# Gate projection units moved from the prompt attention into the sample attention, with packed K and V pages

## The chip, the cores and the metric

One core of a Trainium2 chip runs the whole program. The metric is the device time of one execution in microseconds (us), the median of the runs shown. TensorE (PE) has two clock levels here, 1.2 and 2.4 GHz; the profile gives the granted share, so 0.50 is the lower level and 1.00 the upper.

## The reference

One layer step for 1024 prompt tokens and 32 sample tokens (8 sequences of 4), model width 1024. One projection feeds an mLSTM branch (4 heads), a forgetting attention (8 heads of 64) and two gate fields `ga`, `gb` of 1024 columns each. Both branches are merged by the gates, and a SwiGLU FFN and a gated input embedding follow. What matters here:

```python
fq, fk, fv, f_lf ; ga, gb = parts of rmsnorm(x) @ w_in            # ga, gb: 2 x 1024 columns
# prompt: 8 heads, blocks of 128 queries
logits = q @ k.T * F_SCALE + f_cum[t] - f_cum[s], causal ; y = softmax(logits) @ v
# sample: 512 cached rows per sequence, in pages of 128
kp, vp, lfp = cache_k[page_table], cache_v[page_table], cache_logf[page_table]
f_past = cumsum(lfp) - sum(lfp) ; lp = q @ kp.T * F_SCALE + f_new - f_past
y = softmax([lp, ln]) @ [vp, v_new]
x = x + (sigmoid(ga) * (hm @ w_pa) + sigmoid(gb) * (y @ w_pb)) @ w_out
```

All is float32. Most products are done as three passes of a high and a low part (`fwh`/`fwl`, `acth`/`actl`, `pth`/`ptl`, `vh`/`vl`).

## The kernel before

The program is written by hand, an instruction stream for each engine. It has five phases. Every engine ends a phase with a drain that adds to `phase_done`, and begins the next one when all five have ended (`begin_phase`). Phase 1 projects k and v, phase 2 is the mLSTM branch, phase 3 the prompt attention, phase 4 the sample attention, phase 5 all from the merge to the end. The text calls the phases by these names.

**Gate units.** The gates are 16 blocks of 128 columns ("chunks", numbers from 16 on). For each, SP loads the weights into `fraw` (`load_chunk`), ACT makes `fwh` (`gate_high`), POOL makes `fwl` (`split_chunk`, line 813), PE makes three units of 24 products each (`gate_unit`, line 1797), one unit for each third of the 1056 columns of the tokens, ACT copies each unit from PSUM into `fout` (line 1180), and after the third it stores the chunk to `scratch_zT`. Two PSUM banks alternate, so PE can be two units ahead of ACT. A unit can be cut in two halves of 12 products. Before, all 16 chunks (96 halves) are PE's filling in the prompt attention: the table `FILL` says how many halves follow each of the 8 query blocks of each of the 8 heads, 12 to a head.

**Prompt attention, one head** (`i` is the query block). PE: `logits3(i)`, then `turn_p3(i-1)` (the transposes of the exponentials, line 1912), after `i` = 3, 5, 7 `values3` (line 1929), then the filling. The last block of a head is turned and its values are made in the next head, at `i` = 0 and 1. DVE: `bias3(i)` (a fused add and maximum, line 1491, and `nb`, line 1495), `low3(i-1)` (line 1500), and at four places `out3` (a reciprocal and a product, lines 1509 and 1510). ACT: `exp3(i)` (line 1155), `high3(i-1)` (line 1159), the copies of the gate units, and for the next head `high_qk` and `high_v`. POOL: the low parts `vl`, `fwl`, `qst` and `klo`. From `i` = 4 on the logits use one pair of PSUM banks, so `logits3(i+1)` waits for `nb` of block `i`; `turn_p3(i)` waits for `low3(i-1)`.

**Sample attention.** When all engines have ended phase 3, DVE builds the small operands, POOL issues 32 loads of forget rows (`lfT`, one per page, line 905), SP issues 32 K pages (`ktg`, line 718), then 32 V pages (`vpg`, line 723) of 256 KB each and then `XR` (line 724), the residual of 4224 KB that the merge adds to. DVE makes the running sum of the forget rows (line 1552) and sets `grp_done`. PE waits for it and then works two groups of four sequences: `logits4`, `turn_p4`, `values4` (32 products each for logits and values), `turn_out4`. ACT takes the exponentials (`exp4`), scales (`scale4`) and stores the result. At the start of the phase ACT also clears the semaphores that phase 5 uses again.

**Start of phase 5.** SP issues the first weights (`raw`), the attention result `yst`, the first two gate blocks, `mo5` and `hst5`, the third weights, and then one gate block for each finished output block (`load_gates`, line 741). ACT works in order: high parts of `yst`, sigmoids of gate blocks 0 and 1, of `mo5`, the squares of `hst5`, sigmoids 2 and 3, and then 12 logarithms (line 1258). After three output blocks PE makes 12 column sums (line 2065), of which all but the first four wait for these logarithms.

Of the kernel before, what the change touches and what calls it, by code (L numbers as in the profile page):

```python
# [48 lines left out]
def program(nc, a, o):  # L49

    ctx = ExitStack()
    with ctx:
# [138 lines left out]
        vl = take("vl", [P, NCH, P], F32R)  # L191
        yb = take("yb", [DH, SEQ])
# [15 lines left out]
        ktg = at("ktg", acts_base, [P, DB, PAGES, 4, PAGE])  # L208
        assert acts_base + DB * PAGES * W * 4 <= phase_base
        top[0] = phase_base  # L210
        vpg = take("vpg", [P, DB, PAGES, W])
        lfT = take("lfT", [DB * HF, PAGES * PAGE])
        lfc = take("lfc", [DB * HF, PAGES * PAGE])
        selF = take("selF", [DB * HF, DB, HF, DS])
# [14 lines left out]
        assert top[0] <= ROOM - KC * T * 4, top[0]  # L229
# [70 lines left out]
        def lg4_pair(g):  # L300
            return PAIR[2 - g]
# [118 lines left out]
        past = [x for x in made if x not in (phase_done, consts, dve_own, act_own, pool_own, pool_own2)]  # L420
# [5 lines left out]
        kpg_in = [sem("kpg_in0"), sem("kpg_in1")]  # L426
        vpg_in = [sem("vpg_in0"), sem("vpg_in1")]
# [109 lines left out]
        FILL = [[4, 1, 1, 1, 1, 1, 1, 2]] + [[1, 1, 1, 1, 2, 2, 2, 2]] * (HF - 1)  # L537
        assert all(sum(x) == 12 for x in FILL)

# [3 lines left out]
        def _(sp):  # L543
# [107 lines left out]
            def load_chunk3(g, j):  # L651
                load_chunk(4 + 3 * HM + 2 * g + j, OFF_GA + (2 * g + j) * P)
# [28 lines left out]
            load_chunk3(0, 0)  # L681
            load_chunk3(0, 1)
# [10 lines left out]
            load_row(0)  # L693
            for g in range(HF):
                if g + 1 < HF:
                    load_row(g + 1)
                    load_qk(g + 1)
                    load_chunk3(g + 1, 0)
                if g:
                    store_y(g - 1)  # L700
                if g + 1 < HF:
                    load_v(g + 1)
                    load_chunk3(g + 1, 1)
# [7 lines left out]
            sp.wait_ge(pt_in, 16)  # L711
# [3 lines left out]
            for b in range(DB):  # L715
                for i in range(PAGES):
                    page = sp.value_load(ptb[0:1, b * PAGES + i:b * PAGES + i + 1], min_val=0, max_val=NPOOL - 1)
                    sp.dma_start(ktg[:, b, i].rearrange("p c s -> p (c s)"),
                                 a["cache_kT"][bass.ds(page, 1)].rearrange("a p n -> p (a n)")).then_inc(kpg_in[b // GB], 16)
            for b in range(DB):  # L720
                for i in range(PAGES):
                    page = sp.value_load(ptb[0:1, b * PAGES + i:b * PAGES + i + 1], min_val=0, max_val=NPOOL - 1)
                    sp.dma_start(vpg[:, b, i, :], a["cache_v"][0][bass.ds(page, 1)].rearrange("a p h d -> p (a h d)")).then_inc(vpg_in[b // GB], 16)
            sp.dma_start(XR[:], a["xT"].rearrange("(k p) t -> p k t", p=P)).then_inc(xr_in, 16)
# [74 lines left out]
        def _(pool):  # L799
# [69 lines left out]
            def low_qk(g):  # L869

                pool.wait_ge(qk_hi, 2 * g + 1)
                if g:
                    pool.wait_ge(f_lo, 4 + 3 * HM + 2 * g + 1)
                else:
                    pool.wait_ge(consts, 4)
                nc.gpsimd.tensor_tensor(qst[DH:, g % 2], qd[DH:, :], qst[DH:, g % 2].bitcast(F32), ALU.subtract).then_inc(qk_lo, 1)
                pool.wait_ge(qk_hi, 2 * g + 2)
                pool.wait_ge(qk_lo, 2 * g + 1)
                nc.gpsimd.tensor_tensor(klo[:, g % 2], kd[:], khh[:, g % 2].bitcast(F32), ALU.subtract).then_inc(qk_lo, 1)

            low_qk(0)
            for g in range(HF):
                pool.wait_ge(v_hi, g + 1)
                nc.gpsimd.tensor_tensor(vl[:, :, 0:DH], v3[:], vh[:, :, 0:DH].bitcast(F32), ALU.subtract).then_inc(v_lo, 1)
                if g:
                    split_chunk(4 + 3 * HM + 2 * g + 1)
                if g + 1 < HF:
                    split_chunk(4 + 3 * HM + 2 * g + 2)
                    low_qk(g + 1)
# [11 lines left out]
            pool.wait_ge(pt_in, 16)  # L901
            for b in range(DB):
                for i in range(PAGES):
                    page = pool.value_load(ptb[0:1, b * PAGES + i:b * PAGES + i + 1], min_val=0, max_val=NPOOL - 1)
                    pool.dma_start(lfT[b * HF:(b + 1) * HF, i * PAGE:(i + 1) * PAGE],
                                   a["cache_lfT"][bass.ds(page, 1)].rearrange("a h s -> (a h) s")).then_inc(lfp_in, 16)
# [66 lines left out]
        def _(act):  # L973
# [200 lines left out]
            def gate_out3(g, f):  # L1174
                n, t = 4 + 3 * HM + 2 * g + f // 3, f % 3
                j, u = n % 2, 3 * n + t
                act.wait_ge(f_mm, u + 1)
                if t == 0:
                    act.wait_ge(f_st[j], 16 * (5 + g))
# [7 lines left out]
            for g in range(HF):  # L1187
                done, out = 0, 0
                for i in range(NCH):
# [5 lines left out]
                    if i == 1:  # L1195
                        high_v(g)
                        if g:
                            gate_high(4 + 3 * HM + 2 * g + 1)
# [984 lines left out]
```

## Time and profile before

| | us |
|---|---|
| median of 3 runs (2159.22 to 2162.84) | 2160.6 |
| the profiled execution | 2160.39 |
| its span, from the first to the last instruction | 2158.6 |
| PE busy in the span | 1972.4 (91%) |
| DVE, ACT, POOL busy | 872.4, 518.2, 553.4 |

Busy times overlap between engines. Two engines that are 40% and 91% busy can still wait for each other, so the share of the span says little about one phase: the phase has to be read from windows of it. The rows below do that. A row of a timeline gives the start, the duration, the engine, the line, the operation and what it writes and reads; in brackets how long the engine stood idle before it and what ended the wait.

### The profile page before, as it was taken

To read this page: it belongs to the slowest core of one execution; us is meant where nothing else is said; L and a number is where in the kernel's file an instruction comes from. 1 tells how busy PE (TensorE), PEld (TensorE's weight loads), DVE (VectorE), ACT (ScalarE), POOL (GpSimd) and SP (SyncE) were. 2 spreads that over 40 slices of the span, in tenths; PEclk is the share of its full clock that TensorE was granted. 3 is DMA by queue.
4 is the path that set the end of the run, shared out by engine and by line. 5 is a ranking of instruction groups with operands and counts; after the bars stand their busy time and mean duration, and the time that the engine had idled before them with its cause. 6 is when DMAs were issued, how large, how long until landed. Compare 5 with 4: busy or idle time off the path is not lost.

```text
span 2158.6 us, 30088 instructions
## 1 busy us (share of the span) xinstructions
PE 1972.4 (91%) x11813; PEld 1850.5 (86%) x11813; DVE 872.4 (40%) x1424; ACT 518.2 (24%) x852; POOL 553.4 (26%) x347
## 2 busy tenths in 40 slices
PE   5999999999899899366889999999999999999999
PEld 3777999998888888325879899999999999999899
DVE  3250135443555555212753242444244424442643
ACT  4421323333333333105322210001000100010611
POOL 2221211222122222212222332332233223321531
PEclk8999999998999999668989999999999999999999
DMA  5212532453333431377321121111111111120021
GB/s 164 75 40 83 151 111 91 130 156 112 92 80 97 111 84 50 117 251 258 110 79 39 58 60 39 39 49 48 39 39 49 48 39 39 50 68 24 28 83 44
DMA packets 182100, 179.22 MB, mean 83 GB/s; under 512 B 25642, under 2 KB 149614, under 8 KB 182018
## 3 DMA queue, kind: packets, MB, share of 16 engines
q1 hardware_dynamic: 163692, 156.00, 24.3%
q10 hardware_dynamic: 17302, 21.96, 2.9%
q8 instruction: 55, 0.90, 0.2%
q0 software_dynamic: 1024, 0.13, 0.0%
q14 instruction: 27, 0.22, 0.0%
HBM read 143.13 MB, written 34.94 MB: 82 GB/s over the span
## 4 chain that ended last, share of the span: by engine, by line
PE 74%; DVE 9%; issue 9%; ACT 5%; DMA 1%; POOL 1%; POOLq 1%; ACTq 0%; DVEq 0%; SPq 0%
PE pair L2035 24%; PE bank L2035 20%; PE bank L1797 11%; PE bank L1748 5%; PE pair L1929 3%; PE pair L1748 2%; DVE yb L1509 2%; DVE nb L1495 1%; ACT pth L1159 1%; ACT lg L1155 1%; DVE ptl L1500 1%; PE pair L1727 1%; DVE XR L1692 1%; PE pair L1809 1%; PE pair L1912 1%
## 5 line engine op out<-in xcount | busy, mean ns | idle before, releaser
L1797 PE MATMUL bank<-acth,fwh 128*128 128x352 f32 x768 | 265.3, 345 | 2.6 <-DVE nrow L1477 1.8
L1797 PE MATMUL bank<-actl,fwh 128*128 128x352 f32 x768 | 253.6, 330 | 0.0
L1797 PE MATMUL bank<-acth,fwl 128*128 128x352 f32 x768 | 253.6, 330 | 0.0
L2035 PE MATMUL bank<-acth,wha 128*128 128x352 f32 x640 | 211.6, 331 | 33.7 <-DVE actl L1578 18.9
L2035 PE MATMUL bank<-actl,wha 128*128 128x352 f32 x640 | 208.5, 326 | 0.0
L2035 PE MATMUL bank<-acth,wla 128*128 128x352 f32 x640 | 208.1, 325 | 0.0
L2035 PE MATMUL pair<-hh,whb 128*128 128x352 f32 x528 | 173.6, 329 | 25.0 <-DVE XR L1692 24.5
L813 POOL TENSOR_TENSOR fwl<-fraw,fwh 128x1024 fp32r<-128x1024 f32 x32 | 78.1, 2440 | 389.9 <-ACT fwh L1020 389.9
L919 POOL CAST wha<-raw 128x1024 fp32r<-128x1024 f32 x46 | 51.9, 1128 | 488.4 <-PE pair L2035 208.6
L2035 PE MATMUL pair<-hh,wlb 128*128 128x352 f32 x528 | 169.4, 321 | 0.0
L2035 PE MATMUL pair<-hl,whb 128*128 128x352 f32 x528 | 169.3, 321 | 0.0
L1692 DVE TENSOR_TENSOR XR<-XR,pair 128x352 f32<-128x352 f32 x264 | 133.8, 517 | 76.6 <-PE pair L2035 76.2
L1797 PEld LDWEIGHTS bank<-acth,fwh 128*128 128x128 f32 x768 | 150.8, 196 | 5.5 <-DVE nrow L1477 2.2
L2035 PEld LDWEIGHTS bank<-acth,wha 128*128 128x128 f32 x640 | 122.9, 192 | 36.4 <-DVE actl L1578 19.1
L1797 PEld LDWEIGHTS bank<-actl,fwh 128*128 128x128 f32 x768 | 150.8, 196 | 1.7
L1797 PEld LDWEIGHTS bank<-acth,fwl 128*128 128x128 f32 x768 | 149.9, 195 | 0.0
L919 POOL CAST whb<-raw 128x1024 fp32r<-128x1024 f32 x44 | 48.6, 1105 | 341.1 <-PE pair L2035 340.2
L1306 ACT CAST hh<-un 128x352 fp32r<-128x352 f32 x66 | 32.1, 487 | 407.1 <-DVE un L1668 407.1
L2035 PEld LDWEIGHTS pair<-hh,whb 128*128 128x128 f32 x528 | 99.0, 188 | 33.9 <-DVE XR L1692 33.9
L2035 PEld LDWEIGHTS bank<-actl,wha 128*128 128x128 f32 x640 | 123.2, 192 | 0.3
L2035 PEld LDWEIGHTS bank<-acth,wla 128*128 128x128 f32 x640 | 122.8, 192 | 0.0
L921 POOL TENSOR_TENSOR wla<-raw,wha 128x1024 fp32r<-128x1024 f32 x46 | 114.7, 2494 | 3.7
(355 smaller groups left out, 4610.6 us busy)
## 6 DMA issues: line engine op xcount, KB each, us to landing
raw<-in_w_gu SPq DMA_DIRECT2D x44, 512.0 KB, 3.8
fraw<-in_w_in SPq DMA_DIRECT2D x32, 512.0 KB, 5.3
scratch_zT<-fout ACTq DMA_DIRECT2D x24, 528.0 KB, 4.2
raw<-in_w_down SPq DMA_DIRECT2D x22, 512.0 KB, 3.5
gs<-scratch_zT SPq DMA_DIRECT2D x16, 528.0 KB, 3.7
ktg<-in_cache_kT SPq DMA_DIRECT2D x32, 256.0 KB, 2.9
vpg<-in_cache_v SPq DMA_DIRECT2D x32, 256.0 KB, 2.9
wraw<-in_w_in SPq DMA_DIRECT2D x12, 512.0 KB, 5.1
```

The lines of the kernel that those rows point to most:

```text
L813: nc.gpsimd.tensor_tensor(fwl[j][:], fraw[j][:], fwh[j][:].bitcast(F32), ALU.subtract).then_inc(f_lo, 1)
L919: nc.gpsimd.tensor_copy(hi, raw[:, j]).then_inc(pool_own, 1)
L921: nc.gpsimd.tensor_tensor(lo, raw[:, j], hi.bitcast(F32), ALU.subtract).then_inc(w_split, 1)
L1155: nc.scalar.activation(l, l, ACT.Exp, bias=nb[:, i:i + 1]).then_inc(p_done, 1)
L1159: nc.scalar.copy(pt_view(pth, i), tp_bank(i)).then_inc(pt_hi, 1)
L1306: nc.scalar.copy(hh[:, j, t * TW:(t + 1) * TW], un[:, v % 2, :]).then_inc(h_hi, 1)
L1509: own.step(nc.vector.reciprocal(y, pC[DH:, m * 256:(m + 1) * 256]))
L1692: nc.vector.tensor_tensor(x, x, BANK[4 + u % 4][:, 0:TW], ALU.add).then_inc(x6_done, 1)
L1748: ins = nc.tensor.matmul(BANK[u % 3][0:rows, :], x[:, k, i * P:i * P + rows], w[:, q % 2, k, :], start=n == 0, stop=n == 3 * KC - 1)
L1797: ins = nc.tensor.matmul(BANK[u % 2][:, 0:TW], w[j][:, k, :], x[:, k, cut(t)], start=m == 0, stop=m == 3 * KC - 1)
L1929: ins = nc.tensor.matmul(pC[:, m * 256 + skip:(m + 1) * 256], v[:, j, :], x[:, base + j * 256 + skip:base + (j + 1) * 256], start=n == 0, ...
L2035: ins = nc.tensor.matmul(out, w[i](k), x[j](k), start=n == 0, stop=n == total - 1)
```

## The change

It does four things. Of the 96 halves, 60 stay in the prompt attention (7 to a head, and 2 and 2 at its end) and 36, the 18 units of the last six chunks, are worked in the sample attention between its steps. `out3` of the previous head comes one block later in DVE's order. POOL issues four of the 32 forget-row loads at the end of each head of the prompt attention. K and V of a page come as one piece of 512 KB; the buffer `kvg` holds one group of four sequences (16 pages), and SP issues the second group's pages when `values4(0)` is done. `XR` has lost its place in SBUF during the sample attention, and its load is issued in phase 5 behind `hst5`. PE has no phase barrier between phases 3 and 4. The chunk loads, `gate_high` and `split_chunk` move with the units.

```diff
-        FILL = [[4, 1, 1, 1, 1, 1, 1, 2]] + [[1, 1, 1, 1, 2, 2, 2, 2]] * (HF - 1)
+        FIRST, CHUNKS = 4 + 3 * HM, 2 * KC
+        FILL = [[4, 1, 0, 0, 1, 0, 1, 0]] + [[1, 1, 1, 0, 1, 1, 1, 1]] * (HF - 1)
+        TAIL = (2, 2)
+        IN3 = sum(sum(x) for x in FILL) + sum(TAIL)
+        UNITS4 = 3 * CHUNKS - IN3 // 2
...
 SP, sample attention
-            for b in range(DB):
-                for i in range(PAGES):
...
-                    sp.dma_start(ktg[:, b, i].rearrange("p c s -> p (c s)"),
...
-                    sp.dma_start(vpg[:, b, i, :], a["cache_v"][0][bass.ds(page, 1)].rearrange("a p h d -> p (a h d)")).then_inc(vpg_in[b // GB], 16)
-            sp.dma_start(XR[:], a["xT"].rearrange("(k p) t -> p k t", p=P)).then_inc(xr_in, 16)
+            def load_pages(g):
+                for b in range(GB):
+                    for i in range(PAGES):
...
+                        sp.dma_start(kvg[:, b, i, :], a["cache_kv"][bass.ds(page, 1)].rearrange("a p n -> p (a n)")).then_inc(kvg_in[g], 16)
...
+            load_pages(0)
+            for n in range(FILL_END[1] + 3, FIRST + CHUNKS):
+                load_chunk3(n)
+            sp.wait_ge(o4_mm, 1)
+            load_pages(1)
 SP, phase 5
             sp.dma_start(hst5[:], o["hT"].rearrange("(c p) t -> p c t", p=P)).then_inc(h5_in, 16)
+            sp.dma_start(XR[:], a["xT"].rearrange("(k p) t -> p k t", p=P)).then_inc(xr_in, 16)
 POOL, prompt attention
+            for g in range(HF):
+                for i in range(NCH):
+                    if i == 1:
+                        low_v(g)
+                    for n in chunks_ended(g, i):
+                        split_chunk(n + 2)
+                        ended = n + 3
+                    if i == 4 and g + 1 < HF:
+                        pool.wait_ge(v_lo, g + 1)
+                        low_q(g + 1, f_lo, ended)
+                    if i == 6 and g + 1 < HF:
+                        low_k(g + 1)
+                load_forget(g)
 ACT, sample attention
+            for f in range(UNITS4):
+                gate_out3(IN3 // 2 + f)
+                if f in (5, 12):
+                    exp4(f // 12)
+                if f in (7, 14):
+                    scale4(f // 14)
 DVE, prompt attention
+                for i in range(NCH):
                     bias3(g, i)
-                    low3(g, i - 1)
+                    if i or g:
+                        low3(*((g, i - 1) if i else (g - 1, 7)))
+                    if g and i in (2, 3):
+                        out3(g - 1, i)
                     if i in (5, 6):
                         out3(g, i - 5)
 PE
+            fill(IN3 - sum(TAIL), TAIL[0])
             turn_p3(HF - 1, 7)
+            fill(IN3 - TAIL[1], TAIL[1])
             values3(HF - 1, 3)
             end_phase(pe)
-            begin_phase(pe, 4)
...
+            for f in range(UNITS4):
+                if f == 6:
...
+                    logits4(0)
+                if f == 7:
+                    turn_p4(0)
+                if f == 8:
+                    values4(0)
+                if f == 9:
+                    turn_out4(0)
+                if f == 13:
+                    pe.wait_ge(y4_done, 1)
+                    logits4(1)
+                if f == 14:
+                    turn_p4(1)
+                if f == 15:
+                    values4(1)
+                if f == 16:
+                    turn_out4(1)
+                fill(IN3 + 2 * f, 2)
```

## Rows read from the trace of the kernel before

**Rows 1.** The page's part 2: PE busy in tenths, 40 equal slices.

```profile
PE   5999999999899899366889999999999999999999
```

**Rows 2.** Windows: length, busy (instructions) of PE, PEld, DVE, ACT, POOL; PEclk, DMA share, GB/s.

```profile
551.23:598.82 47.59, 42.11 (x258) 39.62 (x257) 24.89 (x50) 17.45 (x27) 8.32 (x5) 0.89 0.36 90
598.82:643.72 44.90, 41.65 (x274) 39.46 (x273) 24.95 (x49) 17.45 (x27) 10.83 (x6) 0.96 0.36 95
...
688.65:732.09 43.44, 40.17 (x274) 37.96 (x274) 24.95 (x49) 17.45 (x27) 10.80 (x6) 1.00 0.36 98
...
884.00:978.84 94.84, 34.12 (x179) 12.27 (x178) 15.87 (x46) 2.98 (x6) 17.47 (x35) 0.62 0.73 230
978.84:992.55 13.71, 0.00 (x1) 0.00 (x1) 5.69 (x4) 5.37 (x5) 5.74 (x4) 0.50 0.93 286
```

**Rows 3.** The chain that ended last, two heads: start, duration, engine, line, instructions.

```profile
651.51 3.66 PE bank L1797 x23
...
705.89 3.05 PE pair L1929 x24
```

**Rows 4.** DVE's and ACT's groups in one head (699.93 to 743.37): busy us, mean ns.

```profile
L1500 DVE TENSOR_TENSOR ptl<-pair,pth 128x896 fp32r<-128x896 f32 (+7 forms) x9 | 7.2, 795 | 15.2 <-ACT pth L1159 15.2
L1509 DVE RECIPROCAL yb<-pair 64x256 f32<-64x256 f32 x4 | 7.0, 1758 | 0.1
L1491 DVE CUSTOM_DVE_ANT_0 lg<-pair,nF 128x128 f32<-128x128 f32 (+7 forms) x8 | 6.0, 750 | 2.2 <-issue 2.2
L1495 DVE SCALAR_TENSOR_TENSOR nb<-mx,fcol 128x1 f32<-128x1 f32 x8 | 4.3, 542 | 0.3
L1510 DVE TENSOR_TENSOR yb<-pair,yb 64x256 f32<-64x256 f32 x4 | 1.7, 416 | 0.1
...
L1155 ACT ACTIVATE lg<-lg,nb 128x128 f32<-128x128 f32 (+7 forms) x8 | 6.2, 777 | 17.4 <-DVE nb L1495 17.3
L1159 ACT CAST pth<-pair 128x1024 fp32r<-128x1024 f32 (+7 forms) x8 | 5.0, 621 | 2.1 <-PE pair L1912 2.1
```

**Rows 5.** Timeline of POOL and of DVE in one head.

```profile
711.23 2.38 POOL L813 TENSOR_TENSOR fwl<-fraw,fwh 128x1024 fp32r<-128x1024 f32 x1
712.46 1.17 DVE L1495 SCALAR_TENSOR_TENSOR nb<-mx,fcol 128x1 f32<-128x1 f32 x1
```

**Rows 6.** Timeline of the sample attention.

```profile
891.57 0.37 SPq L712 DMA_DIRECT2D qT<-scratch_zT  x1
894.39 34.87 SPq L718 DMA_DIRECT2D ktg<-in_cache_kT  x32
932.21 1.22 DVE L1552 TENSOR_TENSOR_SCAN lfc<-ones,lfT 64x512 f32<-64x512 f32 x1 [36.02 <-DMA lfT<-in_cache_lfT]
968.59 3.64 PE L2004 MATMUL pair<-vpg,pT 128*32 128x512 f32 x32
```

**Rows 7.** The page's part 6: issues, KB each, median us from issue to landing.

```profile
scratch_zT<-fout ACTq DMA_DIRECT2D x24, 528.0 KB, 4.2
...
ktg<-in_cache_kT SPq DMA_DIRECT2D x32, 256.0 KB, 2.9
...
XR<-in_xT SPq DMA_DIRECT2D x1, 4224.0 KB, 13.1
```

**Rows 8.** Windows of the sample attention while pages load, and while XR does.

```profile
905.00:915.00 10.00, 0.00 (x0) 0.00 (x0) 0.00 (x0) 0.00 (x0) 4.58 (x9) 0.50 0.78 250
970.00:975.00 5.00, 2.88 (x28) 0.84 (x20) 1.19 (x7) 0.69 (x1) 0.00 (x0) 1.00 1.03 419
```

**Rows 9.** Timelines of SP, POOL and ACT at the start of phase 5.

```profile
1000.46 6.07 SPq L741 DMA_DIRECT2D gs<-scratch_zT  x2
1007.42 1.04 POOL L919 CAST wha<-raw 128x1024 fp32r<-128x1024 f32 x1 [12.70 <-DMA raw<-in_w_pb]
1009.77 2.04 ACT L1243 ACTIVATE gs<-gs 128x1056 f32<-128x1056 f32 x2
1013.12 6.26 ACT L1258 ACTIVATE rvm<-pair,epsc 128x352 f32<-128x352 f32 x12
```

More of the change, by code:

```diff
@@ L205, in program @@
         XR = at("XR", ROOM - KC * T * 4, [P, KC, T])
[L208 to L214, printed above, removed]
+        top[0] = attn3_base
+        kvg = take("kvg", [P, GB, PAGES, 2 * W])
+        lfT, lfc = lf2[DH:, 0, :], lf2[DH:, 1, :]
+        selF = take("selF", [P, DB, HF, DS])
         mc01 = take("mc01", [NS, NS])
@@ L535, in slot_of, with halves_before, chunks_ended @@
             return (n + 2) % 3
-        FILL = [[4, 1, 1, 1, 1, 1, 1, 2]] + [[1, 1, 1, 1, 2, 2, 2, 2]] * (HF - 1)
-        assert all(sum(x) == 12 for x in FILL)
+        FIRST, CHUNKS = 4 + 3 * HM, 2 * KC
[3 more added lines that the diff above has]
+        UNITS4 = 3 * CHUNKS - IN3 // 2
+        assert IN3 % 6 == 0 and UNITS4 == 18
+        def halves_before(g, i):
+            return sum(sum(x) for x in FILL[:g]) + sum(FILL[g][:i])
+        def chunks_ended(g, i):
+            return range(FIRST + halves_before(g, i) // 6, FIRST + (halves_before(g, i) + FILL[g][i]) // 6)
+        FILL_END = FIRST + halves_before(HF - 1, NCH) // 6, FIRST + IN3 // 6
         block = ctx.enter_context(nc.Block())
@@ L697, in _ @@
                     load_qk(g + 1)
[L698 to L703, printed above, removed]
+                for i in range(NCH):
+                    if i == 2:
+                        if g:
+                            store_y(g - 1)
+                        if g + 1 < HF:
+                            load_v(g + 1)
+                    for n in chunks_ended(g, i):
+                        load_chunk3(n + 3)
+            for n in range(*FILL_END):
+                load_chunk3(n + 3)
             store_y(HF - 1)
@@ new lines, in _ @@
+            low_q(0, consts, 4)
+            low_k(0)
+            pool.wait_ge(pt_in, 16)
+            ended = FIRST + 2
+            for g in range(HF):
+                for i in range(NCH):
+                    if i == 1:
+                        low_v(g)
+                    for n in chunks_ended(g, i):
+                        split_chunk(n + 2)
[6 more added lines that the diff above has]
+                load_forget(g)
@@ L890, in _ @@
+            for n in range(*FILL_END):
+                split_chunk(n + 2)
             end_phase(pool)
@@ L900, in _ @@
                                     pattern=[[DS, DB], [0, DS]], channel_multiplier=-1).then_inc(consts, 1)
[L901 to L906, printed above, removed]
+            for n in range(FILL_END[1], FIRST + CHUNKS - 2):
+                split_chunk(n + 2)
             end_phase(pool)
@@ L1196, in _ @@
                         high_v(g)
-                        if g:
-                            gate_high(4 + 3 * HM + 2 * g + 1)
-                    done += FILL[g][i]
-                    while out < done // 2:
-                        gate_out3(g, out)
-                        out += 1
-                    if i == 5 and g + 1 < HF:
-                        gate_high(4 + 3 * HM + 2 * g + 2)
+                    done = halves_before(g, i)
+                    for f in range(done // 2, (done + FILL[g][i]) // 2):
+                        gate_out3(f)
                     if i in (4, 6) and g + 1 < HF:
                         high_qk(g + 1, i // 6)
+            done = halves_before(HF - 1, NCH)
+            for f in range(done // 2, (done + TAIL[0]) // 2):
+                gate_out3(f)
             high3(HF - 1, 7)
-            for j in range(2):
-                act.wait_ge(f_st[j], 16 * (5 + HF))
+            for f in range((done + TAIL[0]) // 2, IN3 // 2):
+                gate_out3(f)
             end_phase(act)
@@ L1232, in _ @@
             act.wait_ge(y4_st, 16)
+            for j in range(2):
+                act.wait_ge(f_st[j], 16 * (5 + CHUNKS // 2))
             end_phase(act)
@@ L1932, in values3, with fill @@
                 ins.then_inc(pv_mm, 1)
-            first = 4 + 3 * HM
             pe.wait_ge(n_done, 1)
+            def fill(done, count):
+                for h in range(done, done + count):
+                    gate_unit(FIRST + h // 6, h // 2 % 3, h % 2)
             for g in range(HF):
-                half = 0
-                def fill(count):
-                    for h in range(half, half + count):
-                        gate_unit(first + 2 * g + h // 6, h // 2 % 3, h % 2)
                 for i in range(NCH):
                     if i == 0:
-                        fill(FILL[g][0])
-                        half += FILL[g][0]
+                        fill(halves_before(g, 0), FILL[g][0])
                         if g == 0:
```

138 lines of the change are left out of this document (56 added, 82 removed).

## The prediction

> **What bounds the kernel now.** I read the slices first: PE is at 9 tenths nearly everywhere, with one hole in the middle [rows 1]. Windows then say what the hole is: the sample attention and the start of phase 5, 94.84 + 13.71 = 108.5 us from PE's last prompt-attention product (884.0) to its first product of phase 5 (992.55), with 34.12 us of PE work at a mean clock of 0.62 [rows 2]. The change wants to fill it. So the price is a balance: what the prompt attention gives back when it loses filling, what the hole costs with the filling in it, and what moves into phase 5. Each is taken from its own stage.
>
> The prompt attention: a steady head takes 43.44 us where the granted clock stays at 1.00, and 44.90 where it fell for a while (mean 0.96), with the same DVE work of 24.95 us [rows 2]. From the `nb` of block 6 in head 0 to that in head 7 it is seven heads, 314.0 us; the first of these windows is 47.59. PE is busy 40.17 of 43.44, so PE looks like the bound. But an order of dependent steps stands right behind it: the fused add, `nb`, exponential, high part of the block before, its low part, and at four places `out3`, each waiting for the one before, on two engines in order.
>
> **Part 1, prompt attention: 36 halves less.** 23 filling products take 3.66 us [rows 3], 0.159 each, so a half is 1.91 us and 36 are 68.8 us of PE. A steady head loses 5 halves, 9.6 us. It can't get 9.6 us shorter. The chain of DVE and ACT in a head: fused maximum 6.0 and its read-out 0.6 (8 x 0.08), `nb` 8 x 0.22 = 1.8, exponentials 6.2, high parts 5.0, low parts 7.2 - 0.9 = 6.3 (the row has a ninth, of the head before), `out3` 7.0 + 1.7 = 8.7 [rows 4]: 34.6 us. Three things add to it. PE is a link of the chain between blocks 7 and 2: the turn of the last block 1.0, and its values 2.9, a filling half 1.9 and logits 0.4, less some 1.8 of DVE and ACT steps beside them: about 4.4. Then `nb` stands still while POOL works on SBUF: at 712.46 it took 1.17 us and ended with POOL's subtraction, which ran from 711.23 for 2.38 [rows 5]; the eight of a head sum to 4.3 instead of 1.8 [rows 4]. In the new order `low_q`, a subtraction of about that length, starts on POOL straight after ACT's `high_qk` at block 4, just ahead of `nb` of block 5: about 1.7 us in every head. Some steps overlap, so I laid the instructions of one head out step by step with the durations of the timeline, each waiting for its semaphores. With 12 halves this layout gives 43.3 (the row has 43.44); with 7 it gives 40.1, in which PE is busy about 30.5 and waits six times for 0.9 to 2.1 us. Chunk splits that meet an `nb` add 0.4 per head. POOL's forget rows cost nothing: 4 issues of 1.14 us a head on an engine that is busy 10.8 of 43.4 [rows 2]; without that room they'd cost up to 4.6 us a head.
>
> The clock is the open term. At the end of head 0 PE waited twice in short order; the mean clock of that window is 0.89, and it took 47.59 us [rows 2]. In the steady heads a wait before the last values brought 1.5 us in four of six. With six waits a head this will come more often, but most of the slow stretches lie where PE waits anyway; only those at the end of a head are on the chain. I take 2.0 us a head, between 0 and 4.4. So 7 heads: 7 x (40.1 + 0.4 + 2.0) = 297.5, a gain of 16.5. Head 0 loses 5 halves and waits more: 6 gained (4 to 8, by the same layout). The end gets one half less in its head and four in `TAIL`, but loses the wait and the slow clock there: 1.8 lost. **Part 1: 20.7 us gained, between 5 and 40** (40 when the clock never falls, 5 when each head stays at 44.5).
>
> The Trainium skill, "TensorE: Matmul & The Clock Gate", section "HAM oscillation — how this bites in real kernels", says that a PE that pauses between short bursts is put back to half clock again and again. Row and rule agree on the cause; the rule speaks against taking filling out of a head that then pauses. By the rule the seven heads give back almost nothing; it is the third rival.
>
> **Part 2, sample attention with 18 units: about 17 us lost.** I count from PE's last prompt product. Before: barrier at +7.5 (891.57), first page at +10.4 [rows 6], phase 5 at +94.8, PE at +108.5 [rows 2]. The 36 us for which DVE waited for forget rows [rows 6] are gone. Next in line are the pages: 16 x 0.524 MB = 8.39 MB a group. Lower bound: SP issues 32 pages in 34.87 us, 1.09 each [rows 6], 17.4 us and a landing of 2.9 [rows 7]. Upper: 250 GB/s at a DMA share of 0.78 [rows 8] is 320 GB/s at full share, 26.2 us. The long rows of `XR` ran at 419 [rows 8]; a packed page has 4 KB rows, so I take 20.0, + 2.9 + 1.3 for a chunk store beside it: first group in at +34 (31 to 41). Until then PE has six units, 22.9 us. ACT empties the first only after the barrier and its 66 semaphore clears, which the trace doesn't show (0 to 8 us, I take 4; up to 7.7 is hidden by the pages). So PE is ready at about +30.5 and waits to +34. Then: logits 4.5 (3.4 at full clock; 32 products took 3.64 [rows 6]), unit, turn, unit, values: 3.8 + 0.8 + 3.8 + 4.7, to +51.6. Only now SP may issue the second group: 20.0 + 2.9 + 2.6 beside two stores, in at +77. PE meanwhile has five units and the small products, to +74.4, and waits 2.7. Logits 4.5, five units 19.1, turn, values, turn 6.2: +106.9. Copy, issue and landing of the last store 0.8 + 4.2 [rows 7]: phase 5 at +112, PE at +125.6, against +108.5: **17 us lost, between 9 (no wait for pages) and 30 (320 GB/s)**.
>
> **Part 3, `XR` into phase 5: 10 us lost.** Before, its 4.33 MB landed while nobody waited. Now they stand in SP's queue behind `hst5` and ahead of gate blocks 2 and 3. The queue is full there: DMA share 0.93 from 978.84 on [rows 2], and 4.33 MB at 419 GB/s [rows 8] are 10.3 us. The two gate issues went out from 1000.46 on; their sigmoids ran at 1009.77 right behind the squares, and the 12 logarithms at 1013.12 [rows 9]. All three are in ACT's order, so a gate block that lands 10 us later moves the logarithms by 10, PE's column sums wait for these, and the norm of the mLSTM heads behind them too. I find no later wait that takes it back. Bounds: 0, if the two blocks pass `XR`, and 12. A gain is excluded: issued behind the last V page, `XR` took 13.1 us [rows 7] and had landed before phase 5.
>
> **Sum**, against the profiled execution of 2160.39 (span 2158.6, 1.8 around it; the median is 2160.6, so the two can be used alike): 2160.4 - 20.7 + 17 + 10 = 2166.7.
>
> **Rivals.** First, faster: the clock stays up and pages come as fast as they are issued. Then 40 gained, 9 and 10 lost: 2140; with 2 heads in 7 disturbed, 2146. For it: two of the six steady heads did without a fall before. Against: six waits a head instead of three. It decides where a head stays below 39.5 us. 0.25. Second, no queueing of `XR`: the gate blocks land in time, and the sum is 2157; for it, that the transfer is spread over 16 engines; against, that the third weights, issued right behind `hst5`, kept POOL waiting 12.70 us until 1007.42 [rows 9]. 0.15. Third, clearly slower: every pause halves the clock and the slow stretch falls on the chain, so that heads stay at 44.5: 5 gained, 17 and 10 lost, 2182. It decides from a head of 44 us. For it, the 47.59 us window; against, that a slow PE has slack in blocks 4 to 7. 0.2. The forecast, heads of 42 to 43, pages near 400 GB/s, `XR` queued: 0.4, from 2160 to 2174.
>
> **How the numbers follow.** About 4.3 us either way is no change (0.2%, what a measurement of this kernel can tell). Faster: the first rival 0.25 and part of the second, 0.32. Slower: the third, 0.2, and most of the forecast, 0.28. Same: the rest, 0.2. The range takes in most of the first rival and most of the third: 2142 to 2184; for the forecast alone 2160 to 2174.
>
> **What would show it.** A steady head of 42.5 us in the windows, with DVE busy some 25 as before and PE about 31 to 34; waits of PE for `nb` and low parts of 8 to 10 us a head; `nb` of block 5 near 2 us. In the sample attention a PE wait for the pages of 3 us twice and phase 5 at +112 after the last prompt product. In phase 5 logarithms 30 to 35 us after its first PE product instead of 20.6. Wrong would be: heads under 39 (the chain of DVE and ACT isn't the bound, or falls of the clock cost nothing), or column sums that don't wait (then `XR` costs nothing).

## The result and the profile after

| | before | after |
|---|---|---|
| median, us | 2159.91 (2159.15 to 2162.84) | 2180.68 (2178.36 to 2181.33) |
| ratio | | 1.0095, interval 1.0082 to 1.0108 |
| profiled execution, us | 2160.39, span 2158.6 | 2178.36, span 2176.7 |
| end of PE's last prompt product (E) | 884.04 | 865.36 |
| from E to PE's first product of phase 5 | 108.5 | 133.9 |
| from there to the first logarithm of phase 5 | 20.6 | 30.8 |

The changed kernel is 0.95% slower. Its profiled execution is the fastest of its four, so the spans differ by 18.1 us where the medians differ by 20.8. Those 18.1 are a balance of three stages: 18.7 gained in the prompt attention, 25.4 lost in the sample attention, 10.2 lost at the start of phase 5, and 1.1 in what comes later.

Windows of after, in the columns of [rows 2]: three heads of the prompt attention, then the sample attention from E on, then the wait of phase 5.

```profile
593.11:633.81 40.70, 32.16 (x212) 29.81 (x212) 22.29 (x49) 15.15 (x23) 10.63 (x9) 0.96 0.30 79
717.53:757.57 40.04, 30.94 (x212) 28.47 (x212) 23.91 (x49) 15.57 (x24) 10.51 (x8) 1.00 0.40 93
757.57:802.57 45.00, 35.48 (x212) 32.83 (x212) 25.85 (x50) 15.25 (x23) 10.44 (x8) 0.89 0.29 71
865.36:985.90 120.54, 100.08 (x610) 81.30 (x610) 15.96 (x46) 15.24 (x28) 11.87 (x8) 0.90 0.51 184
985.90:999.30 13.40, 0.00 (x1) 0.00 (x1) 5.69 (x4) 5.37 (x5) 5.76 (x4) 0.51 0.94 289
```

The hole of [rows 2] is full now: PE works for 100.1 of 120.5 us, at a mean clock of 0.90 instead of 0.62. But the stage has become 25.7 us longer, from 94.84. And the seven heads, from each of which five halves were taken, 9.6 us of PE work, take 293.5 us instead of 314.0, only 2.9 us less for each.

PE's waits of after, first from 523 to 870 (prompt attention), then from 865 to 1010: what was waited for, us in total, times, longest.

```profile
PE pair L1949 <- DVE ptl L1546: 26.2, 24, 1.6
PE pair L1937 <- DVE nb L1541: 25.9, 19, 3.0
PE pair L1966 <- DVE ptl L1546: 16.7, 8, 3.8
...
PE bank L2079 <- DVE actl L1615: 17.2, 1, 17.2
PE pair L2016 <- DMA kvg<-in_cache_kv: 10.4, 2, 7.1
PE bank L1834 <- ACT fout L1217: 6.0, 1, 6.0
```

The same in before, from 523 to 884:

```profile
PE pair L1929 <- DVE ptl L1500: 18.8, 15, 2.4
PE pair L1912 <- DVE ptl L1500: 4.4, 8, 1.6
PE pair L1900 <- DVE nb L1495: 2.7, 8, 1.1
```

In the prompt attention PE now waits 69 us for VectorE, where it waited 26. In the sample attention it waits for the first copy, and twice for pages. The timeline of after has the places (start, us, engine, line, instructions, idle time before and its releaser):

```profile
872.80 0.37 SPq L735 DMA_DIRECT2D qT<-scratch_zT  x1
875.64 17.10 SPq L733 DMA_DIRECT2D kvg<-in_cache_kv  x16
879.09 0.81 ACT L1217 COPY fout<-bank 128x352 f32<-128x352 f32 x2 [14.52 <-issue]
902.75 6.03 PE L2016 MATMUL pair<-kvg,qz 128*32 128x512 f32 x32 [3.33 <-DMA kvg<-in_cache_kv]
918.19 3.64 PE L2034 MATMUL pair<-kvg,pT 128*32 128x512 f32 x32
922.60 17.38 SPq L733 DMA_DIRECT2D kvg<-in_cache_kv  x16
951.10 5.75 PE L2016 MATMUL pair<-kvg,qz 128*32 128x512 f32 x32 [7.07 <-DMA kvg<-in_cache_kv]
...
1026.38 1.08 ACT L1289 ACTIVATE gs<-gs 128x1056 f32<-128x1056 f32 x1 [9.35 <-DMA gs<-scratch_zT]
1030.11 1.89 ACT L1304 ACTIVATE rvm<-pair,epsc 128x352 f32<-128x352 f32 x4
```

The barrier ends at 872.80, ACT's first copy comes 6.3 us later, behind its clears. The first pages are in at 902.75, the second group's pages are issued when the first group's values are through and are in at 951.10. In phase 5 ACT waits 9.35 us for gate block 2, and the logarithms stand behind it ([rows 9] has the same two lines of before).

### The profile page after: what moved, and what is told of

It is laid out like the page before. It is cut to its first block, busy times and chain, and to the rows that moved or that the text cites. A ratio compares the mean times of both kernels' runs of the same rounds, so it can differ in the third digit from the quotient of the medians.

```text
span 2176.7 us, 29896 instructions
## 1 busy us (share of the span) xinstructions
PE 1979.3 (91%) x11813; PEld 1857.1 (85%) x11813; DVE 867.3 (40%) x1424; ACT 519.2 (24%) x852; POOL 552.3 (25%) x347
## 4 chain that ended last, share of the span: by engine, by line
PE 72%; DVE 9%; issue 7%; ACT 5%; DMA 3%; SPq 1%; ACTq 0%; POOL 0%; DVEq 0%; POOLq 0%
PE pair L2079 24%; PE bank L2079 20%; PE bank L1834 12%; PE bank L1785 5%; PE pair L1785 2%; DVE yb L1555 2%; PE pair L1966 2%; ACT pth L1195 1%; ACT lg L1191 1%; DVE ptl L1546 1%; DVE nb L1541 1%; DMA kvg<-in_cache_kv 1%; PE pair L1764 1%; DVE XR L1729 1%; SPq L732 1%
## 5 line engine op out<-in xcount | busy, mean ns | idle before, releaser
L1729 DVE TENSOR_TENSOR XR<-XR,pair 128x352 f32<-128x352 f32 x264 | 133.9, 517 | 77.2 <-PE pair L2079 76.8
```

The costliest lines, as they stand in the source:

```text
L1729: nc.vector.tensor_tensor(x, x, BANK[4 + u % 4][:, 0:TW], ALU.add).then_inc(x6_done, 1)
```

## The experiments

Each ratio is taken against runs of the kernel before on the same chip, whose medians lie between 2157.8 and 2161.0; so from row to row the ratios are to be compared, not the medians. This table gives, for each kernel's profiled execution, E, and from E on PE's first logits on pages of group 0 and of group 1, and PE's first product of phase 5; the last column is the time from that product to the first logarithm. Each number is the start of a row of the timeline.

| kernel | median us | ratio to before (interval) | E | pages 0 | pages 1 | phase 5 | logarithm |
|---|---|---|---|---|---|---|---|
| before | 2159.91 | 1 | 884.04 | +54.9 | +65.3 | +108.5 | 20.6 |
| after | 2180.68 | 1.0095 (1.0082 to 1.0108) | 865.36 | +37.4 | +85.7 | +133.9 | 30.8 |
| e1_xr_late | 2167.09 | 1.0044 (1.0029 to 1.0059) | 866.03 | +37.8 | +85.2 | +135.3 | 21.1 |
| e2_before_xr | 2167.31 | 1.0046 (1.0031 to 1.0060) | 882.20 | +54.8 | +65.2 | +106.5 | 30.5 |
| e3_clears_late | 2178.37 | 1.0095 (1.0069 to 1.0122) | 865.40 | +38.6 | +86.5 | +135.1 | 30.5 |
| e4_one_load | 2171.01 | 1.0060 (1.0037 to 1.0083) | 866.25 | +38.0 | +78.9 | +124.9 | 30.4 |
| e5_fill96 | 2186.15 | 1.0126 (1.0098 to 1.0155) | 893.69 | +34.8 | +77.4 | +111.1 | 30.7 |
| e6_forget_early | 2159.90 | 1.0000 (0.9986 to 1.0013) | 879.36 | +30.0 | +47.8 | +110.7 | 21.2 |
| e7_forget_packed | 2147.01 | 0.9938 (0.9920 to 0.9957) | 880.84 | +34.8 | +55.1 | +96.8 | 20.9 |
| e8_both | 2136.26 | 0.9894 (0.9866 to 0.9923) | 872.33 | +38.8 | +60.4 | +93.4 | 20.9 |
| e9_after_no_recip | 2135.65 | 0.9878 (0.9853 to 0.9903) | 822.62 | +34.5 | +83.1 | +131.6 | 30.6 |
| e11_after_nb1 | 2163.49 | 1.0016 (0.9996 to 1.0035) | 848.89 | +37.3 | +85.0 | +132.7 | 30.9 |
| e12_before_nb1 | 2143.50 | 0.9922 (0.9894 to 0.9950) | 866.01 | +54.9 | +65.3 | +109.4 | 21.1 |
| e13_both_nb1 | 2119.42 | 0.9807 (0.9785 to 0.9829) | 858.70 | +38.8 | +60.2 | +93.8 | 21.0 |

### XR in the queue of phase 5: e1_xr_late and e2_before_xr

e1 is the changed kernel with XR behind the gate blocks 2 and 3:

```diff
-            sp.dma_start(XR[:], a["xT"]...).then_inc(xr_in, 16)
             for c in range(2, KC):
...
                 load_gates(c % 2, (12 + c) * P)
+                if c == 3:
+                    sp.dma_start(XR[:], a["xT"]...).then_inc(xr_in, 16)
```

> The changed kernel with one thing moved: SP issues the load of XR behind the gate blocks 2 and 3 of phase 5 instead of ahead of block 2. Theory (the queue: 4.3 MB of XR stand ahead of the gate blocks, and the Ln chain of phase 5 waits for sigmoid 2): the first Ln comes about 20.6 us after PE's first product of phase 5, as before the change, instead of 30.8, and the kernel takes 2180.7 - 10.2 = 2170.5 us (2168 to 2173). Rival (the gate blocks are late for another reason, for instance the zT stores that end shortly before): the Ln stays at 30 us and the time at 2180 (2178 to 2182).

e2 is the kernel before with the same line moved from the end of the sample attention to behind `hst5`.

> The kernel before with one thing moved: XR's load goes from the end of the sample attention to behind hst5 in phase 5, where the changed kernel has it. Theory (the queue): the first Ln comes at 30.8 us after PE's first product of phase 5 instead of 20.6, and the time is 2160 + 10 = 2170 us (2168 to 2172). A smaller loss is possible if the load of XR had also slowed something in the sample attention. Rival (XR costs nothing by itself; the 10 us of the changed kernel belong to what ran in the sample attention): 2160 (2158 to 2162).

Timeline of ACT in e1:

```profile
1018.38 1.07 ACT L1290 ACTIVATE gs<-gs 128x1056 f32<-128x1056 f32 x1
1020.00 1.09 ACT L1290 ACTIVATE gs<-gs 128x1056 f32<-128x1056 f32 x1 [0.56 <-DMA gs<-scratch_zT]
1022.40 6.82 ACT L1305 ACTIVATE rvm<-pair,epsc 128x352 f32<-128x352 f32 x12
```

And in e2:

```profile
1015.41 1.08 ACT L1243 ACTIVATE gs<-gs 128x1056 f32<-128x1056 f32 x1 [9.35 <-DMA gs<-scratch_zT]
1019.16 1.89 ACT L1258 ACTIVATE rvm<-pair,epsc 128x352 f32<-128x352 f32 x4
```

The same wait of 9.35 us appears in the old kernel when only XR's line moves, and it is gone from the new kernel when only that line moves back. By the ratios it is 1.0095 to 1.0044, 11 us, in one direction and 1.0046, 10 us, in the other. This term is shown, from both sides. (Both times lie about 1 us under the ranges that I expected; the runs of before beside them, at 2157.8, are some 2 us under those of the result.)

### The first copy and the second load: e3_clears_late and e4_one_load

e3 moves ACT's loop of semaphore clears from the start of the stage to behind the sixth gate copy. e4 drops the second load; the second group works on the first group's pages.

> The changed kernel with ACT's semaphore clears moved from the start of the sample attention to behind the sixth of its gate copies. Theory (the pages bound the first half): PE's wait of 6.0 us for the first copy goes, but the first pages still land about 37.4 us after the end of the last prompt product, so PE's wait for them grows from 3.3 to about 9 us: 2179 to 2181, a gain of 0 to 1 us. Rival (the clears are on the path): the page wait stays near 3 us and the time falls by 6 to 2174.5 (2173 to 2176).

> The changed kernel without the second load of pages: the second group of samples works on the pages of the first. Theory (the ring: the second group's pages can only be issued when the first group's values are through, and PE waits 7.1 us for them and then runs its logits at half clock): the 7.1 us go and 1 to 3 us of slow logits: 2170.5 to 2173.5. Rival (PE's own work and its clock bound the stage: 100 of its 120.5 us are busy, and the clock falls back where the wait is filled): 2178 to 2181.

PE's waits of e3 from 860 to 1040:

```profile
PE pair L2017 <- DMA kvg<-in_cache_kv: 18.9, 2, 12.5
PE bank L2080 <- DVE actl L1616: 17.2, 1, 17.2
```

The wait for the first copy is gone, and the wait for pages grew from 10.4 to 18.9 us: the clears cost nothing, as the prediction had it ("up to 7.7 is hidden by the pages"). The rival falls.

PE's rows on pages in e4:

```profile
904.27 5.70 PE L2014 MATMUL pair<-kvg,qz 128*32 128x512 f32 x32 [3.90 <-DMA kvg<-in_cache_kv]
919.39 3.64 PE L2032 MATMUL pair<-kvg,pT 128*32 128x512 f32 x32
945.15 3.64 PE L2014 MATMUL pair<-kvg,qz 128*32 128x512 f32 x32
```

Without the second load the second logits follow without a wait, and take 3.64 us instead of the 5.75 that they take in after behind a wait of 7.07. The stage is 9.1 us shorter (+124.9 instead of +133.9), the kernel by 0.35%, 7.6 us. So the second load is worth 8 to 9 of the 25.4 us; the other 16 are not waits for it.

### The change without the move: e5_fill96

The six blocks go back into the heads; packed pages, ring, early forget rows, DVE's order and XR's place stay. The edit begins so:

```diff
-        FILL = [[4, 1, 0, 0, 1, 0, 1, 0]] + [[1, 1, 1, 0, 1, 1, 1, 1]] * (HF - 1)
-        TAIL = (2, 2)
+        FILL = [[4, 1, 1, 1, 1, 1, 1, 2]] + [[1, 1, 1, 1, 2, 2, 2, 2]] * (HF - 1)
+        TAIL = (0, 0)
```

> The changed kernel with its six gate blocks put back into the prompt attention (12 halves in every head, in the pattern of the kernel before); the packed pages, the ring of 16, the early forget rows and XR's place stay. Theory (the ring by itself loses little, the blocks make the sample attention long): the heads return to about 44.5 us, the last prompt product comes as late as before the change, first pages at +36 us after it, first group through at about +50, the second load 26 to 28 us behind that, PE's first product of phase 5 at +105 to +110 (before: +108.5, changed kernel: +134.0); with the 10 us of XR about 2158 + 10 = 2168 us (2164 to 2173), ratio to before 1.003 to 1.007. Rival (the ring, not the blocks, makes the stage long: second group as late as in the changed kernel): PE's first product of phase 5 at +125 to +134, time 2185 to 2193, ratio 1.013 to 1.016.

The time is that of the rival, the mechanism is not: the ring by itself costs 2.6 us (+111.1 against +108.5), near what I expected, and XR its 10. But E comes at 893.69, 9.7 us later than in before, with the same 96 halves. One row per kernel shows it, from the `nb` of block 6 in head 0 to that in head 7, in the columns of [rows 2]. Before:

```profile
551.23:865.26 314.03, 289.01 (x1890) 273.29 (x1889) 174.62 (x344) 120.22 (x187) 72.74 (x34) 0.96 0.32 86
```

After:

```profile
550.77:844.23 293.46, 229.76 (x1468) 212.46 (x1469) 169.77 (x344) 107.68 (x164) 71.69 (x56) 0.94 0.29 74
```

e5:

```profile
552.48:874.81 322.33, 286.72 (x1885) 275.40 (x1886) 171.59 (x343) 120.25 (x187) 87.62 (x65) 0.94 0.31 83
```

So full heads in the changed kernel's order take 8 us more than in before, and 11 more than the 311.2 that they take in e6, which has before's order and loads the forget rows early too: it isn't these loads. PE's waits in these windows have the place. Before (551.23 to 865.25), then e5 (552.48 to 874.81):

```profile
PE pair L1929 <- DVE ptl L1500: 16.4, 14, 2.2
PE pair L1965 <- DVE ptl L1545: 26.1, 7, 3.7
```

In e5 PE waits 3.7 us in every head for the low part of the last block, and in its order POOL's split of a block meets the first `nb` of a head, just ahead of that low part (timelines of POOL and DVE):

```profile
656.98 2.35 POOL L833 TENSOR_TENSOR fwl<-fraw,fwh 128x1024 fp32r<-128x1024 f32 x1 [5.85 <-ACT fwh L1056]
...
657.57 1.77 DVE L1540 SCALAR_TENSOR_TENSOR nb<-mx,fcol 128x1 f32<-128x1 f32 x1
```

In before the stops are at the third and the seventh `nb`. They sum to about the same in both (17 and 18 us), so their place could be what matters. But that is argued: the order of the blocks on ACT and POOL and the place of `out3` change together in e5, none was tried by itself, and e12 below shows that the stops cost before about their sum as well.

What e5 does show: against it, the move of the 36 halves gave 28.3 us in the prompt attention and took 22.9 in the sample attention. So with the heads in this order the move brought some 5 us (the medians differ by 5.5, though the intervals of the two ratios overlap); what came with it cost more. It also shows that ring and blocks lose time together: the ring without blocks costs 2.6 us, and the blocks without the second load (e4) still 16.

### Parts of the change in the kernel before: e6_forget_early and e7_forget_packed

e6 loads the forget rows in the prompt attention and leaves K and V as they were. e7 also loads K and V as one packed piece per page, all 32 at once, into the place of the activations, which is free when no gate block runs in the stage.

```diff
-        ktg = at("ktg", acts_base, [P, DB, PAGES, 4, PAGE])
-        top[0] = phase_base
-        vpg = take("vpg", [P, DB, PAGES, W])
+        top[0] = acts_base
+        kvg = take("kvg", [P, DB, PAGES, 2 * W])
```

> The kernel before with one part of the change alone: the forget rows are loaded during the prompt attention (on partitions 64 to 127, beside the buffer of y), XR's load waits for the second group's logits because its place overlaps them. Theory (64 page loads on one queue bound the stage; the last V pages land near 967 us): PE starts its first logits 10 to 15 us sooner and then waits for pages, and the time stays, 2154 to 2159 us, ratio 0.998 to 1.001. Rival (the scan's wait of 36 us for the forget rows is the stage's bound): the time falls by 13 to 30 us, 2128 to 2145, ratio 0.986 to 0.994.

> The kernel before with two parts of the change, the forget rows loaded in the prompt attention and K and V as one packed piece per page, but all 32 pages loaded at once (no ring: the place of the activations is free when no gate block runs in the stage). Theory (half the loads: 32 issues of 1.07 us, the last page in about +62 us after the last prompt product): PE ends the stage near +78 and starts phase 5 near +93 instead of +108.5: 2158 - 14 = 2144 us (2140 to 2150), ratio 0.991 to 0.996. Rival (the bytes bound the load, 17 MB at the 250 GB/s of the stage before are 67 us, so nothing is won by fewer pieces): 2154 to 2158, ratio 0.998 to 1.

PE's rows on pages in e6:

```profile
909.32 5.66 PE L1990 MATMUL pair<-ktg,qz 128*32 128x512 f32 x32 [11.15 <-DMA ktg<-in_cache_kT]
927.15 5.28 PE L1990 MATMUL pair<-ktg,qz 128*32 128x512 f32 x32 [7.04 <-DMA ktg<-in_cache_kT]
945.24 6.46 PE L2009 MATMUL pair<-vpg,pT 128*32 128x512 f32 x32 [9.05 <-DMA vpg<-in_cache_v]
962.84 6.20 PE L2009 MATMUL pair<-vpg,pT 128*32 128x512 f32 x32 [8.61 <-DMA vpg<-in_cache_v]
```

And in e7:

```profile
915.59 6.51 PE L1982 MATMUL pair<-kvg,qz 128*32 128x512 f32 x32 [15.70 <-DMA kvg<-in_cache_kv]
935.98 6.55 PE L1982 MATMUL pair<-kvg,qz 128*32 128x512 f32 x32 [6.76 <-DMA kvg<-in_cache_kv]
```

The 36 us wait for forget rows of [rows 6] was the longest wait of the stage, and taking it away alone gains nothing (1.0000): PE then waits four times for pages, and the last of 64 loads still sets the end. Half as many loads, twice as large, are in 28 us earlier (counted from E, +55.1 against +83.5) and gain 0.62%, 13 us.

### The move in another size and place: e8_both

Two blocks (six pieces) instead of six blocks go into the sample attention, all ahead of the first logits; the second pages go into the place of the activations, issued when those pieces are through. The clears stand as in e3 and `XR` as in e1. Parts of the edit:

```diff
+        kvg1 = at("kvg1", acts_base, [P, GB, PAGES, 2 * W])
...
-            sp.wait_ge(o4_mm, 1)
+            sp.wait_ge(f_mm, 3 * (FIRST + CHUNKS))
             load_pages(1)
...
-        assert IN3 % 6 == 0 and UNITS4 == 18
+        assert IN3 % 6 == 0 and UNITS4 == 6
```

> The changed kernel with the place and the number of the moved pieces corrected: 12 halves (six pieces, two blocks) instead of 36 are worked in the sample attention, all ahead of the first logits, where PE waits for pages anyway; the second group's pages then go into the place of the activations, issued as soon as those six pieces are through instead of after the first group's values; the clears stand behind the sixth copy and XR behind the gate blocks 2 and 3. Theory: the prompt attention gains about 0.5 us per half moved, 6 us; the second pages are issued at +33 us and in at +62, PE starts phase 5 near +93 instead of +108.5: 2158 - 6 - 15 = 2137 us (2132 to 2143), ratio 0.988 to 0.993. Rival (the prompt attention gains nothing from a third of the move, since its heads wait for VectorE and ScalarE): 2143 to 2147; further rival (the two loads disturb each other and the stores): 2150 or more.

SP's row on pages in e8, in the timeline:

```profile
882.63 35.65 SPq L737 DMA_DIRECT2D kvg<-in_cache_kv  x32
```

All 32 loads go out in one row: by the time SP has issued the first 16, the six pieces are through, so the ring has no stop. PE starts phase 5 at +93.4, 40 us sooner than in after and 15 sooner than in before, and E is 11.7 us earlier than in before. The time, 2136.26, is what the theory gave (2137), though in other parts, 24.7 us under the runs of before beside it where 21 were said: the heads gave more than the 6 us I took, part of it because the profiled execution of before has one head of 47.59 us (e2, e6 and e7, with its order, have 879.4 to 882.2 for E). e8 changes the number of the pieces, the second load, the clears and `XR` together; no run changes the number alone.

### What sets a head: e9, e11, e12, e13

e9 leaves out the division of the prompt attention. e11, e12 and e13 replace `nb` by an operation with one input from SBUF, in after, before and e8:

```diff
-                nc.vector.scalar_tensor_tensor(out=nb[:, i:i + 1], in0=mx[:, i:i + 1], scalar=f, in1=f,
-                                               op0=ALU.add, op1=ALU.subtract, reverse1=True).then_inc(nb_done, 1)
+                nc.vector.tensor_scalar(nb[:, i:i + 1], mx[:, i:i + 1], -1.0, None, ALU.mult).then_inc(nb_done, 1)
```

> The changed kernel without the division of the prompt attention: y is the undivided product, one copy out of PSUM in place of a reciprocal of 1.76 us and a product of 0.42 us, four times in a head. Theory (with 7 halves in a head the chain VectorE to ScalarE to PE sets its length, PE waits 69 us in the prompt attention for it): each head gets 3 to 5 us shorter, the time 2180 - 28 = 2152 us (2140 to 2160), ratio 0.990 to 1.000. Rival (a head of the changed kernel is set by PE's own products and its clock, so VectorE's work beside them is free): 2175 to 2181.

> The changed kernel with the one VectorE operation that stands still while POOL works (nb, two inputs from SBUF, 0.22 us alone and 1.4 to 2.3 us in nine places of the trace) replaced by a product of mx with -1, one input: the shift by the forget gate's column, which only rounds, is left out. Theory (these stops lie in the chain of the head): nine stops of 15 us in all go, of which half to two thirds is on the path: -8 to -10 us, 2171 us (2166 to 2175). Rival (the heads have slack where the stops fall): 2178 to 2181.

> The kernel before with the same replacement of nb. Its stops are 7 of 0.95 us (third strip of a head) and 7 of 1.63 us (seventh strip). Theory (PE's products set its heads for the most part): -3 to -8 us, 2153 us (2150 to 2157). Rival (the stops lie wholly on the path of the head): -15 to -18 us, 2141 to 2145. Rival the other way (no effect): 2157 to 2161.

> The corrected version (six pieces ahead of the first logits, second pages in the place of the activations, clears and XR late) with the same replacement of nb. Theory (heads of 10 halves are set by the chain, with stops in it): 2136 - 8 = 2128 us (2122 to 2133). Rival: no effect, 2134 to 2138.

The same seven heads, e9:

```profile
548.62:799.46 250.84, 217.35 (x1475) 203.68 (x1474) 124.28 (x316) 107.62 (x164) 71.55 (x56) 0.97 0.34 86
```

e11:

```profile
549.30:829.44 280.14, 226.59 (x1468) 211.41 (x1469) 152.38 (x343) 107.60 (x164) 71.62 (x56) 0.93 0.30 78
```

e12:

```profile
553.76:847.22 293.46, 277.14 (x1890) 265.05 (x1889) 152.80 (x344) 120.79 (x187) 72.93 (x34) 0.99 0.35 92
```

e13:

```profile
551.10:837.31 286.21, 251.96 (x1713) 238.84 (x1712) 152.40 (x344) 114.05 (x177) 80.86 (x59) 0.98 0.34 89
```

From after to e9 DVE's busy time falls by 45.5 us, the seven heads by 42.6; from after to e11 by 17.4 and 13.3; from before to e12 by 21.8 and 20.6. From before to after DVE's time falls by 4.9 and PE's by 59.3, and the heads by 20.6. Work taken off VectorE is worth 77 to 94% of its time, work taken off PE about a quarter. A part of this comes through the clock: in e9 and e12 its mean rose by 0.03, and PE's own products took 12 us less in each; in e11 it did not rise. DVE is busy only for 58% of the window in after (169.77 of 293.46). My reading is that it is on the path nearly all of that time, since each of its steps waits for a step of ACT or PE and they for it.

My expectation for e12 was wrong: I took PE for the main bound of the old heads, and the rival (the stops lie wholly on the path, 2141 to 2145) has the time, 2143.5. With e9 the size was wrong the same way, 45 us gained where I expected 28. e11 and e13 too came out faster than their ranges (2163.5 against 2166 to 2175, 2119.4 against 2122 to 2133): I had put half to two thirds of the stops on the path. With the stops gone, heads of 12, 10 and 7 halves take 41.9, 40.9 and 40.0 us: moving a half out of a head is worth 0.3 to 0.5 us there. e13 beats both kernels: 2119.4 us, 1.9% under before.

## Why the prediction was right or wrong

Sign and range were right, 2180.7 in 2142 to 2184. The forecast's own span, 2160 to 2174, was not: 20.8 us were lost where 6.6 were said. Point by point:

- **Prompt attention, 20.7 gained: 18.7 (884.04 to 865.36).** That the total is so near is partly luck. The seven heads took 293.5 us where 297.5 were said, a gain of 20.6 instead of 16.5, of which 2.7 come from the one head of 47.59 in the profiled execution of before (seven heads are 311.2 to 311.4 in e2, e6 and e7). Head 0 gained 0.5 up to its mark (551.23 to 550.77) where 6 were said; only three of its five halves stand ahead of the mark. The end lost 2.3 (18.8 to 21.1 us) where 1.8 were said. Inside a head the account is near. The layout of 40.1 had 1.7 of stops in it, 38.4 without. e11, which has none, has 40.0, and 40.5 with the old length of `nb` (0.22 instead of 0.15, eight times). So the stops cost 41.9 - 40.5 = 1.4 a head (2.1 said). The 2.1 between 40.5 and 38.4 I put down to falls of the clock (2.0 said); that is as good as the layout, and no run shows it by itself. The long `nb` of block 5 came in five of the eight heads (1.8 to 2.2 us), not in every one. DVE, PE and the waits per head came about as told: 24, 31 to 35, and 8.6 us.
- **The third rival, heads at 44.5, did not come.** The clock did fall more, 0.94 over the seven heads instead of 0.96, and one head with 0.89 took 45.00, but that head also has stops of `nb` of 1.79 and 2.19 us. In e11 the mean clock is 0.93 and the heads are 40.0. That the rival's time, 2182, is near the measured one is chance: what it loses in the heads was lost in the sample attention. The rule of the Trainium skill, "TensorE: Matmul & The Clock Gate", section "HAM oscillation — how this bites in real kernels", agrees with the trace in that a PE which pauses often loses its clock (0.94 against 0.96). The price in time was small, as if the slow stretches lay mostly where PE would wait; that is argued, not shown.
- **Sample attention, 17 lost: 25.4.** This is the term that was mis-sized, by 8.4. First pages +34 said, +37.4 measured; values of group 0 through at +51.6, +56.5; second pages +77, +85.7; last piece +106.9, +116.7; phase 5 +112, +120.5. Two sizes failed. The load: I took 20.0 us of transfer, from XR's 419 GB/s, with 2.9 and a little for stores. From first issue to first use it was 27.1 us (875.64 to 902.75) where 24.2 were said, and 29.3 from the end of the first group's values to the second group's first use where 25.4 were said. In e5, whose stage has no gate blocks, the two are 24.5 (904.00 to 928.52) and 25.3. So the transfer itself was 1.6 us too short in the first case. The rest, 2.6 and 4.0 us where I allowed 1.3 and 2.6, I put down to the blocks' own stores and weights beside the pages, since e5 has neither. The clock: both page logits ran behind a wait and took 6.03 and 5.75 us, where I took 4.5; e4's second took 3.64. The windows below give the granted clock of after's two page logits, 0.60 and 0.63, and of its first values, 1.00. Of the 9.8 us by which the last piece came later than said, the loads thus have about 3.4 and 3.9, the clock 1.5 and 1.3.
- **The clears, 4 us, hidden:** 6.3 us, and hidden (e3).
- **XR, 10 lost: 10.2** (20.6 to 30.8 us to the first logarithm), shown by e1 and e2. The second rival is out.
- **What the sum did not ask** is whether the move has the right size. Six pieces fit under the first pages, as the text said ("Until then PE has six units"), and in e8 they cost nothing (phase 5 at +93.4, against +96.8 in e7, which has none). Of the twelve behind the first logits, 12 x 3.8 = 46 us, five ran while the second group's pages loaded, a wait that the ring itself had made (18.8 us in e5), and seven lay under no page load. For the twelve the prompt attention gave 7.0 us (E of 865.36 against 872.33 in e8). The text had both prices and did not put them side by side.

Windows of after on the page logits of both groups and the values of group 0, in the columns of [rows 2]:

```profile
902.75:908.78 6.03, 6.03 (x33) 1.38 (x33) 0.00 (x0) 1.04 (x1) 2.08 (x1) 0.60 0.48 132
951.10:956.85 5.75, 5.75 (x33) 1.32 (x33) 0.00 (x0) 0.00 (x0) 0.00 (x0) 0.63 0.00 0
918.19:921.83 3.64, 3.64 (x34) 1.01 (x33) 0.00 (x0) 0.00 (x0) 0.00 (x0) 1.00 0.02 5
```

Products of the same number and size take 6.03 and 5.75 us near the lower of the two levels of TensorE's clock (1.2 GHz) and 3.64 us at the upper (2.4 GHz). The slow ones stand behind a wait, the fast ones behind filling work.

The remaining 1.1 us of the spans lie after the first logarithm and are within what these runs differ by.

## What to carry to other kernels

Filling work may be moved into a hole up to the wait that it covers, and no further: here eleven of 18 pieces ran while pages loaded, and the stage still grew by 22.9 us against e5. Before taking work off the busiest engine, ask which engine's time the stage follows: here the heads followed a VectorE that was busy for 58%, and replacing one operation of 0.22 us that stopped beside GpSimd brought about as much (17 us) as taking six gate blocks out of the heads (18.7). A ring that frees a place late pays the whole latency of its load again; look for a place that comes free earlier.

## What was not expected of the hardware

`nb`, with two inputs from SBUF, stops where it meets a subtraction on POOL and ends with it: 14 times in before, 18.1 us together beyond its own 0.22, nine times in after, 15.4 us. Five `nb` of after that start while POOL issues a load of forget rows don't stop. Timelines of after:

```profile
749.46 2.39 POOL L892 TENSOR_TENSOR qst<-qd,qst 64x1024 fp32r<-64x1024 f32 x1 [12.86 <-issue]
...
750.03 1.84 DVE L1541 SCALAR_TENSOR_TENSOR nb<-mx,fcol 128x1 f32<-128x1 f32 x1
```

With one input it started nine times under such a subtraction in e11 and twenty times in e12, and never took more than 0.16 us. The stops were in the prediction; that so much of their sum is the kernel's time was not. The replacement brought 17 us in after and 17 in before (by the medians and ratios), of which 64 x 0.07 = 4.5 us can be the shorter operation itself. The Trainium skill, "SBUF — State Buffer", section "Who interferes with whom", says that a VectorE instruction with two SBUF inputs contends with a GpSimd instruction that reads SBUF, and calls the port pair that they share an exclusive lock; the rows agree.

Sixteen pages take longer where their load begins in an empty queue: in e7 the second 16 pages are in 20.4 us after the first (8.39 MB, 411 GB/s), while the first 16 there, which begin in an empty queue, take 24.4 us from their first issue (891.20), as does a load of 16 alone in e5 (24.5).
